# Exchanging the two heads' halves of odd chunks in one operand group, so that products use all four 64x64 tiles of TensorE

### What is the reference?

```
# gated DeltaNet, in 8 chunks of C = 64 tokens
L = strict(k_beta k^T * decay)
T = inverse(I + L)
u, w = T (v beta), T (k_beta exp g)
for each chunk:                       # the walk over the state
    v_new = u_i - w_i state
    o_i   = q_i state + qk_i v_new
    state = state exp(g_last) + k_i^T v_new

# RWKV-7, token by token (the kernel does it in the same chunked form)
S_t = S_{t-1} diag(w_t) + (S_{t-1} a_t) b_t^T + v_t k_t^T
y_t = S_t r_t
```

### What was edited?

**New layout.** Some matrices are now stored with the two heads' halves exchanged in odd chunks: `side(a, c, flipped)` gives for head a and chunk c the half `HALVES[a ^ (c & 1)]` if the matrix is flipped. In RWKV these are LTs, Xs, AKs, RB, RK, U, Vs, btok and ktok, while Pst, XTs, AKV, WTs and atok stay as they were; in DeltaNet Pst, XTs, AKV and atok are flipped and the rest is not. `products` and `turned` have two new arguments: the operands lie as `from_` says, the result as `to` says. Where these differ, an odd chunk's operand on partitions 0 to 63 gives a result on 64 to 127, and the other way about. Four matmuls in a row then sit on the four different 64x64 tiles of the array (rows by columns: 0/0, 64/64, 0/64, 64/0). Where they are equal, all matmuls stay on 0/0 and 64/64 as before.

**Banks.** Results of odd chunks go to another PSUM bank than those of even ones: `duo(j)` is half of banks j and j+1, `wide(j)` both in full, `two(x)` the same view (odd and even chunks apart) of one bank or of a matrix in SBUF.

**Which products have `from_` unlike `to`.** Levels: P and X, not Q. RWKV: AKs Vs, `decayed`, U (u0), Vs, ktok, btok; not WTs, atok and the turned LTs. DeltaNet: WTs, U, Vs, atok; not `decayed`, btok and the turned LTs. The rest keeps two tiles.

**XTs** at level 1 is no longer made by VectorE from LTs (two operations gone). Xs is turned by TensorE once more (16 matmuls, `turned(duo(...), Xs, ...)`) and ScalarE copies the result.

**Outputs of RWKV.** In odd chunks U RB and Vs RK land on the other half of bank 5, apart from Hs times the query in bank 4. VectorE collects them in three operations of 4 chunks instead of one copy of 8 (`y`).

**Order of `second_half`.** The two single `fill`s after `outputs` become one `fill(2)`, after which TensorE waits for `rb_ready`; WTs and U follow together; the others are put in another order, and the new turned Xs comes at the end, after `post_sum`. The diff, cut to its core:

```diff
+        def duo(j):
+            return PS[:, j:j + 2, 0:NCH // 2 * C].rearrange("p a (i t) -> p a i t", t=C)
+        def side(a, c, flipped):
+            return HALVES[a ^ (c & 1 if flipped else 0)]
...
+            def products(o, l, r, from_, to):
+                for c in range(NCH):
+                    for a in range(2):
+                        h = side(a, c, from_)
+                        m = mm(o[side(a, c, to), c % 2, c // 2], l[h, c], r[h, c])
                 return m
...
                 for c in range(NCH):
+                    apart = rw and c % 2 == 1
                     for h in HALVES:
-                        o = bank(4)[h, c]
-                        mm(o, Hs[h, c], chunks(query_k[k])[h, c], True, False)
-                        m = mm(o, U[h, c], RB[k][h, c], False, not rw)
-                        if rw:
-                            m = mm(o, Vs[k][h, c], RK[k][h, c], False, True)
+                        o = bank(4)[h, c // 2 + 4 * (c % 2) if rw else c]
+                        mm(o, Hs[h, c], chunks(query_k[k])[h, c], True, apart)
...
+                    if apart:
+                        for a, h in enumerate(HALVES):
+                            s, o = HALVES[1 - a], bank(5)[h, c // 2]
+                            mm(o, U[s, c], RB[k][s, c], True, False)
+                            m = mm(o, Vs[k][s, c], RK[k][s, c], False, True)
...
-                    for c in range(NCH):
-                        m = heads(bank(1), LTs, Xs, c)
-                    m.then_inc(p_out, 1)
+                    products(duo(1), LTs, Xs, rw, not rw).then_inc(p_out, 1)
...
-                        for c in range(NCH):
-                            m = heads(bank(2), XTs, Pst, c)
-                        m.then_inc(x_out, 1)
+                        products(duo(1), XTs, Pst, not rw, rw).then_inc(x_out, 1)
...
-                        m = heads(bank(3), Pst, XTs, c)
+                    products(two(bank(3)), Pst, XTs, not rw, not rw).then_inc(q_out, 1)
...
-                fill(1)
-                if levelled:
-                    pe.wait_ge(atok_ready, n + 1)
-                    for c in range(NCH):
-                        x = heads(bank(5), atok, XTs, c)
-                    x.then_inc(wt_out, 1)
-                fill(1)
+                fill(2)
                 if coming:
                     pe.wait_ge(rb_ready, n + 2)
...
+                    products(two(bank(5)) if rw else duo(0), atok, XTs, not rw, False).then_inc(wt_out, 1)
+                    products(duo(0) if rw else duo(2), XTs, AKV, not rw, rw).then_inc(u0_out, 1)
...
+                if coming:
+                    pe.wait_ge(xs_ready, 5 * (n + 1) + 1)
...
+                    turned(duo(0 if rw else 2), Xs, rw, not rw).then_inc(at_out, 1)
...
-                        do.tell(dve.tensor_copy(sq[:, 0], PS[:, 4, :]), post_sq, 4 + m * 2 + 1)
+                        y = two(chunks(sq[:, 0]))
+                        do(dve.tensor_copy(y[:, 0], bank(4)[:, 0:4]))
+                        do(dve.tensor_copy(y[:, 1], bank(4)[:, 4:8]))
+                        do.tell(tt(y[:, 1], y[:, 1], bank(5)[:, 0:4], ALU.add), post_sq, 4 + m * 2 + 1)
...
-                    do(tt(XTs, LTs, over_chunks(level1T), ALU.mult))
-                    do.tell(tt(XTs, XTs, over_chunks(istack), ALU.add), xt_ready, 6 * (r - 1) + 1)
...
+                    act.wait_ge(at_out, 2 * r)
+                    do.tell(fn(two(XTs), duo(0 if rw else 2), ACT.Copy), xt_ready, 6 * (r - 1) + 1)
```

More of the change, by code:

```diff
@@ L512, in mm, with turned @@
                 return pe.matmul(o, l, r, start=first, stop=last)
[L514 to L517 removed]
+            def products(o, l, r, from_, to):
[3 more added lines that the diff above has]
+                        m = mm(o[side(a, c, to), c % 2, c // 2], l[h, c], r[h, c])
                 return m
[L520 removed]
+            def turned(o, src, from_, to, by=None):
                 for c in range(NCH):
[L523 to L524 removed]
+                    for a in range(2):
+                        h = side(a, c, from_)
+                        m = mm(o[side(a, c, to), c % 2, c // 2], src[h, c], istack[h] if by is None else by[h, c])
                 return m
@@ L678, in walk_steps @@
                     if rw:
[L679 to L682, removed]
+                        for a in range(2):
+                            s = side(a, c, rw)
+                            mm(d[HALVES[a]], ktok[k][s, c], Vs[k][s, c], True, False)
+                    for a in range(2):
+                        s = side(a, c, rw)
+                        m = mm(d[HALVES[a]], btok[k][s, c], U[s, c], not rw, True)
                     m.then_inc(dh_out, 1)
@@ L735, in second_half @@
                 if levelled:
-                    for c in range(NCH):
-                        x = heads(bank(0), XTs, AKV, c)
-                    x.then_inc(u0_out, 1)
+                    products(two(bank(5)) if rw else duo(0), atok, XTs, not rw, False).then_inc(wt_out, 1)
+                    products(duo(0) if rw else duo(2), XTs, AKV, not rw, rw).then_inc(u0_out, 1)
                 if coming:
-                    turned(bank(1), LTs).then_inc(at_out, 1)
+                    turned(two(bank(4 if rw else 5)), LTs, rw, rw).then_inc(at_out, 1)
@@ new lines, in second_half @@
+                if here:
+                    fill(1)
+                    if levelled:
+                        pe.wait_ge(wts_ready, n + 1)
+                    if coming and rw:
+                        pe.wait_ge(atok_ready, n + 2)
+                    elif coming:
+                        pe.wait_ge(xs_ready, 5 * (n + 1) + 1)
+                    post_sum(4 + 2 * m + 1 if rw else m + 1, 0, 5)
+                if coming:
+                    pe.wait_ge(xs_ready, 5 * (n + 1) + 1)
+                    if rw:
+                        pe.wait_ge(ktok_ready, n + 2 - GDN_PAIRS)
+                    else:
+                        pe.wait_ge(atok_ready, n + 2)
+                    turned(duo(0 if rw else 2), Xs, rw, not rw).then_inc(at_out, 1)
@@ L1260, in inverse_steps @@
                     dve.wait_ge(p_out, q)
-                    do.tell(tt(Pst, bank(1), over_chunks(level(lv)), ALU.mult), ps_ready, q)
+                    do.tell(tt(two(Pst), duo(1), over_two(level(lv)), ALU.mult), ps_ready, q)
                     yield
@@ L1809, in second_half @@
                     act.wait_ge(wt_out, n + 1)
-                    do.tell(fn(WTs, bank(5), ACT.Copy), wts_ready, n + 1)
+                    do.tell(fn(two(WTs), two(bank(5)) if rw else duo(0), ACT.Copy), wts_ready, n + 1)
                 if coming:
@@ L1815, in second_half @@
                     act.wait_ge(u0_out, n + 1)
-                    do.tell(fn(U, bank(0), ACT.Copy), u0_ready, n + 1)
+                    do.tell(fn(two(U), duo(0 if rw else 2), ACT.Copy), u0_ready, n + 1)
                 if coming:
```

108 lines of the change are left out of this document (58 added, 50 removed).

### What did one profiled run look like?

How to read it: one execution, slowest core, us unless ns; L and a number is a source line. 1 busy time by engine, 2 the same in 40 slices (tenths; PEclk the granted TensorE clock), 3 DMA queues, 4 the chain that set the end, 5 groups by cost and what they waited for, 6 DMA issues and landing times.

```text
span 2031.0 us, 38560 instructions
## 1 busy us (share of the span) xinstructions
PE 1916.8 (94%) x16327; PEld 1368.6 (67%) x16327; DVE 1224.9 (60%) x2177; ACT 525.5 (26%) x910; POOL 37.3 (2%) x48
## 2 busy tenths in 40 slices
PE   6999989878999999999999999999889799999998
PEld 6355555444478888888546666666665388888887
DVE  5455564466677787887744555565455567457663
ACT  3423323545032331000222222223221233230001
POOL 0000000000100000000000000000000000000000
PEclk6899989878989999999899999999999899999999
DMA  9111101210625564443111001110301224322231
GB/s 303 55 43 43 33 4 28 84 42 1 208 83 150 170 188 116 139 129 86 35 55 36 25 26 33 30 31 15 126 3 43 83 81 127 84 83 83 84 97 68
DMA packets 219972, 160.18 MB, mean 79 GB/s; under 512 B 13080, under 2 KB 208283, under 8 KB 219804
## 3 DMA queue, kind: packets, MB, share of 16 engines
q1 hardware_dynamic: 208924, 115.80, 20.4%
q0 software_dynamic: 10880, 41.95, 6.2%
HBM read 155.62 MB, written 2.10 MB: 78 GB/s over the span
## 4 chain that ended last, share of the span: by engine, by line
PE 86%; DVE 8%; ACT 2%; DMA 2%; issue 1%; SPq 1%; DVEq 0%; ACTq 0%
PE PS L512 86%; DMA arena<-in_rwkv_w_o_dram 1%; DMA arena<-in_w_mod_dram 1%; ACT hT L1771 1%; SPq L403 1%; DVE arena L1261 0%; ACT arena L1985 0%; DVE arena L1274 0%; ACT arena L1971 0%; PE PS L955 0%; DVE soft L1456 0%; DVE arena L1717 0%; DVE hT L1718 0%; DVE arena L1714 0%; DVE arena L1349 0%
## 5 line engine op out<-in xcount | busy, mean ns | idle before, releaser
L512 PE MATMUL PS<-arena 64*64 64x64 f32 (+5 forms) x12440 | 1191.1, 278 | 58.1 <-ACT arena L1985 14.2
L512 PEld LDWEIGHTS PS<-arena 64*64 64x64 f32 (+2 forms) x12440 | 867.9, 150 | 416.4 <-issue 262.0
L512 PE MATMUL PS<-hT,arena 128*128 128x256 f32 (+3 forms) x1904 | 565.5, 449 | 21.0 <-ACT hT L1771 11.2
L512 PEld LDWEIGHTS PS<-hT,arena 128*128 128x128 f32 (+2 forms) x1904 | 359.5, 193 | 163.8 <-issue 102.3
L1550 DVE TENSOR_TENSOR arena<-arena,PS 128x256 f32<-128x256 f32 x280 | 117.9, 421 | 133.0 <-PE PS L512 127.6
L2018 ACT ACTIVATE arena<-arena 128x256 f32<-128x256 f32 x128 | 53.3, 416 | 256.8 <-DVE arena L1550 256.7
L1999 ACT ACTIVATE arena<-PS 128x256 f32<-128x256 f32 x40 | 15.4, 385 | 349.7 <-PE PS L512 349.6
L1141 DVE SCALAR_TENSOR_TENSOR arena<-arena,cond 128x256 f32<-128x256 f32 x192 | 93.1, 485 | 6.9
L1517 DVE TENSOR_TENSOR arena<-arena 128x512 f32<-128x512 f32 x64 | 44.3, 692 | 80.8 <-PE PS L512 79.4
L1274 DVE SCALAR_TENSOR_TENSOR arena<-arena,PS 128x64 f32<-128x64 f32 x84 | 23.6, 281 | 99.8 <-PE PS L512 98.3
L1261 DVE TENSOR_TENSOR arena<-PS,cst 128x512 f32<-128x512 f32 x60 | 41.5, 692 | 63.5 <-PE PS L512 62.6
(11 more groups left out here) (266 smaller groups left out, 1320.1 us busy)
## 6 DMA issues: line engine op xcount, KB each, us to landing
arena<-in_w_mod_dram POOLq DMA_DIRECT2D x40, 1024.0 KB, 7.3
arena<-in_w_up_dram SPq DMA_DIRECT2D x128, 256.0 KB, 4.6
arena<-in_w_down_dram SPq DMA_DIRECT2D x128, 256.0 KB, 3.8
arena<-in_w_in_dram SPq DMA_DIRECT2D x19, 512.0 KB, 3.9
arena<-in_w_mod_dram SPq DMA_DIRECT2D x8, 1024.0 KB, 12.1
arena<-in_w_out_dram SPq DMA_DIRECT2D x4, 1024.0 KB, 6.4
arena<-in_rwkv_w_r_dram SPq DMA_DIRECT2D x8, 512.0 KB, 4.2
arena<-in_rwkv_w_k_dram SPq DMA_DIRECT2D x8, 512.0 KB, 4.8
```

The source lines that it names most:

```text
L512: return pe.matmul(o, l, r, start=first, stop=last)
```

### What were the times without the change?

| | |
|---|---|
| runs | 2028.79, 2029.67, 2035.32 us |
| span of the profiled execution | 2031.0 us |
| TensorE matmul / weight load busy | 1916.8 us (94%) / 1368.6 us (67%) |
| VectorE, ScalarE, GpSimd busy | 1224.9 (60%), 525.5 (26%), 37.3 us (2%) |
| chain that ended last | TensorE 86%, VectorE 8%, ScalarE 2%, DMA 2% |
| 64x64-tile matmul records | 10752 (10112 with 64 columns moving, 640 with 128) |

### What happened to the run time?

Change in run time: -3.1%.

| | before | after |
|---|---|---|
| median of the runs made side by side | 2031.15 us (2028.79 to 2035.32, 4 runs) | 1968.68 us (1967.94 to 1969.40, 4 runs) |
| ratio, with its 95% interval | | 0.9685 (0.9667 to 0.9704) |
| span of the profiled execution | 2031.0 us | 1967.0 us |

The change makes the kernel 3.1% faster. The two profiled spans differ by 64.0 us; 73 were forecast for them.

A forecast was written before the change was run, and what follows sets the result against it. TensorE, busy 94% of the span, was taken as the bound. Four-tile products were to save 58.0 us in RWKV and 15 in DeltaNet, 73 off 2031.0, giving 1958.0 profiled and 1957 us as median; range 1943 to 2010.

The forecast's parts named there:

- case A: Whole kernel: four matmuls run at once on four tiles, giving 1957 us, or 1944 to 1975; chance 0.66.
- Four at once: Flipped products of 16 matmuls: on four tiles they take 0.467 us instead of 0.934, saving 0.467 each.
- B: Rival: TensorE's instruction rate is limited, something like 25 ns a record; about 2009 us, 1985 to 2025; chance 0.14.
- C: Rival: column halves share one path for moving operands, so flipped products stay at 0.934 us; 14.7 us slower, 2044; chance 0.13.
- D: Rival: four at once, but VectorE or ScalarE late nearly everywhere; half the saving left, about 1995 us; chance 0.07.
- Decayed and outputs: RWKV second half, per turn: decayed products fall from 3.5 to 1.75 us, saving 1.75; outputs save 0.93.
- `rb_ready`: RWKV second half: TensorE waits 0.42 us for the mask, delayed by three output-collecting operations on VectorE.
- `settle`: RWKV first half, step 3: the X product's saving there is lost to waiting for VectorE, 0.47 us in turns with settle.
- RWKV 58.0: RWKV stage: summed over its turns, less waits and turns bound by weights or VectorE, the change saves 58.0 us.
- DeltaNet 15: DeltaNet stage: first and second halves together save 15 us, with less counted where VectorE has little free time.
- some 3 us free: DeltaNet first halves of m = -1 and 0: VectorE has only this much idle, so savings counted are 1.5 and 2 us.
- Four flipped products save 1.87 less Xs and an island: DeltaNet second halves: WTs, U, Vs, atok save 1.87 us, less 0.47 for Xs and 0.34 for an added 64x64 run between fills.

The follow-up runs named there:

- e4: Changed kernel with no halves exchanged anywhere (two tiles throughout), its new order and extra work kept: 2048.75 us, ratio 1.0084 to the kernel before.
- e10: e7 with RWKV's outputs issued a pair of chunks at a time, same-half and crossed tiles by turns: 1953.59 us, ratio 0.9622 to the kernel before.
- e6: Changed kernel with TensorE's step-3 wait in RWKV on ScalarE's post_rs instead of VectorE's whole settle: 1961.26 us, ratio 0.9650 to the kernel before.
- e8: Changed kernel with two of four taps of DeltaNet's short convolution left out (less VectorE work): 1960.85 us, ratio 0.9648 to the kernel before.
- e3: Changed kernel with halves unexchanged in RWKV only (two tiles there, four in DeltaNet): 2032.23 us, ratio 0.9997 to the kernel before.
- e0: The changed kernel timed again, unedited, as base for later edits: 1966.95 us, ratio 0.9671 to the kernel before.
- e5: Changed kernel with fill(3) in place of fill(2) behind the outputs in RWKV turns: 1964.63 us, ratio 0.9671 to the kernel before.
- e7: Changed kernel with both the third fill behind RWKV's outputs and the earlier-released step-3 wait: 1954.64 us, ratio 0.9617 to the kernel before.
- e2: Changed kernel with halves unexchanged in DeltaNet only (two tiles there, four in RWKV): 1985.17 us, ratio 0.9777 to the kernel before.
- e9: Kernel before the change with two of four taps of DeltaNet's short convolution left out: 2030.71 us, ratio 0.9998 to the unedited kernel before.
- e1: Changed kernel with even chunks first, then odd, in every product and turned block: 1995.10 us, ratio 0.9829 to the kernel before.

### Why was the prediction right, and where it was not?

The forecast was case A, 1957 us, range 1943 to 2010; 1968.68 came.

- **Four at once (0.467 us a product): right.** 0.46 in the rows above. B's floor is refuted: a mean of 14.4 ns a record stands over 32 and more. C is refuted by the same rows; its price was near (17 us measured in e4, 14.7 forecast). D is refuted for RWKV, where the turn is 98% TensorE. The rule in the Trainium skill, "TensorE: Matmul & The Clock Gate", Part 3 (What overlaps and what doesn't), as the prediction took it, would have made the flipped product as long as before; the trace disagrees, 0.46 against 0.93. It disagrees too with the floor of some 25 ns from start to start that the same page of the Trainium skill states (Back-to-back issue gap): here the mean is 14.4.
- **Decayed and outputs (1.75 and 0.93 a turn): nearly.** Together 2.56 of 2.68 came. From the first decayed matmul to the first of the outputs it is 3.54 us before and 1.80 after, so 1.75 came there, and the outputs gave 0.81. What is short belongs to the step "0.93 taken, since runs of three overlap today": they overlapped with the other half's tile, but four tiles need the turns that e10 gives (0.29 more).
- **`rb_ready` (0.42) and `settle` (0.47 more a turn): right.** 0.4 and 0.9 in the waits; e6 gives the wait for `settle` back.
- **RWKV 58.0: right,** 58.3.
- **DeltaNet 15: the step that failed.** By stretches the forecast comes to 1.6 (0.1 + 1.5), 3.4 (1.4 + 2), 4.1 (1.1 + 3) and 6.0 (1.1 + 4.9); measured were 1.2, 0.8, 5.1, 2.4. Of the 6.0 the last P (0.47) and WTs and U of the last pair (0.93) come behind the end of the stretch, so 4.6 stand against the 2.4. That VectorE bounds the first two was allowed for, and e8 shows it for the first; but the "some 3 us free" are in no row: the earlier trace rows give 4.0 of 18.00 and 5.1 of 28.75. The miss of 2.6 in the second is for the most part clock: e3, whose DeltaNet is instruction for instruction that of the changed kernel, was granted the full clock there:

```profile
168.20:227.10 58.90, 52.88 (x829) 29.42 (x830) 34.08 (x59) 18.61 (x28) 0.00 (x0) 1.00 0.14 37
```

  58.9 us where the changed kernel took 60.6, so 2.5 of 3.4 at an equal clock. In the changed kernel the windows show 1.2 GHz for 3.4 us, and what was ahead:

```profile
218.60:226.10 7.50, 4.38 (x23) 1.67 (x22) 6.62 (x12) 2.00 (x4) 0.00 (x0) 1.00 0.00 1
226.10:229.50 3.40, 3.40 (x8) 1.50 (x5) 0.22 (x1) 0.00 (x0) 0.00 (x0) 0.51 0.00 0
```

  TensorE was busy 4.38 of 7.50 us before it fell. In e3 it was busy the same 4.38 of the same 7.50 (216.8 to 224.3) and kept 2.4 GHz, so the fall is not settled by this piece alone. It is the rule all the same: e0, e5, e6, e7 and e10, with the same DeltaNet, all show 0.97 and 60.5 to 60.6 us, and e3 is the exception. Why is open.
- **The end of DeltaNet misses 2.2 us, 2.4 of 4.6.** "Four flipped products save 1.87 less Xs and an island" holds only where a fill stands between a product and the next that needs it. In the second half of m = 1 no projection is left, so those `fill`s issue nothing. TensorE's waits of the changed kernel, 293.5 to 312 us:

```profile
PE PS L526 <- issue: 1.3, 2, 0.7
...
PE PS L526 <- DVE arena L1348: 0.9, 1, 0.9
PE PS L526 <- ACT arena L1847: 0.8, 1, 0.8
PE PS L526 <- DVE arena L1359: 0.4, 1, 0.4
```

  3.4 us; in its own second half (299 to 312.7) the kernel before had two, 1.6 together, and then no other until the wait for L1261 that both kernels have near the end of the stretch (0.7 and 0.6):

```profile
PE PS L512 <- DVE arena L1329: 1.0, 1, 1.0
...
PE PS L512 <- issue: 0.6, 1, 0.6
```

  The mask of RB, ScalarE's copy of U (L1847), the scaling of AKV and, at the first product of m = 2, XTs, which now waits for the turned Xs to be copied: each is late once nothing lies between. From the start of that second half to the turned Xs it is 13.4 us (293.5 to 306.85), where all of the second half took 13.5 before, so with Xs nothing was saved there. The two sets of waits differ by 1.8 us. The fourth stretch of e2 prices the same piece: the new order by itself cost 1.6 us more than its terms and four tiles brought 0.8 less, together the 2.2 and the 0.2 by which the forecast had been rounded down (4 for the 4.2 of nine products).
- **Attention and the first MLP unchanged: right in sum** (711.68 and 711.59), but the 1.4 us of DeltaNet's last products fall into this stretch too. 0.8 of them still stood 18 us into it (TensorE at 362.49 before, 353.58 after), and none where the first MLP begins. What took them was not looked into.
- **The last MLP unchanged: 2.5 us wrong,** at a lower granted clock and with the same instructions. All of it is in the last 165 us: 167.0 us at 0.98 after, 164.5 at 1.00 before. It is no scatter: in the last 164.5 us all eleven profiled kernels with the change in them, e3 and e4 too, show 0.98 or 0.99, and the two without it (the kernel before and e9) 1.00. The cause is open. The start's -1.4 is scatter.
- **A count that is off:** 13 flipped products for each of 4 pairs and 14 for each of 8 are 164, not 156. The most that could be saved is thus 98 us (76.6 + 14 + 7.4), not 94; the 73 does not rest on it.

In one sum: 73 forecast + 0.3 (RWKV) - 6.9 (DeltaNet and start) - 2.5 (last MLP) + 0.1 (attention and first MLP) = 64.0. RWKV gave what was worked out for it, by the mechanism that was forecast. Of the 9 us that are missing some 4 are clock (1.7 and 2.5), 1.4 the start's scatter, 2.2 the end of DeltaNet and 1.3 its last products; the rest cancels.

### What carries over to other kernels?

Where products are smaller than the array in both directions, count tiles: matmuls that leave two of four 64x64 tiles idle can go at twice the rate, as here, once every other operand block is stored on the other half, if TensorE is the engine that ends the stage. Let the four tiles come by turns, matmul by matmul. Price what that needs (an extra product, an extra operation to collect a result from another bank) at each place where no other work covers it, because there the saving turns into waits; a wait that the faster engine now meets may be released earlier, as here one of 4.8 us in all (e6).

### What did the runs show of the hardware that was not expected?

- Four 64x64 float32 matmuls with 64 columns moving run at once when rows and columns both differ by turns: a record every 14.4 ns, from the same rows to both column halves included.
- TensorE starts matmuls of a later product on a free tile ahead of earlier ones that wait for a busy tile (e1: two start while six records of the product ahead have yet to), but it does not look eight matmuls ahead: even chunks first kept 54 of 82 us (e1), and runs of three on one tile cost 0.29 us of 4.34 (e10).
